# Hybrid decoder trunk on 8 cores: attention and cross heads issued one block ahead, first K and q from undivided x, last tile in halves

### What does this kernel compute?

```python
def reference(x, mem, positions, norm_g, w_in, ...):       # x (4, 4096, 1024), mem (4, 256, 1024)
    h = rmsnorm(x, norm_g)
    q, k, v, g_attn, u_conv, g_conv, q_cross, g_cross, merge = split(h @ w_in)
    a = sliding_window_attention(q, k, v, positions, sinks)   # 8 q heads, 2 kv heads, window 128, ALiBi
    y_attn = (a * silu(g_attn)) @ w_o_attn
    c = conformer_conv(u_conv, ...)                           # GLU, causal depthwise conv 31, LayerNorm, swish
    y_conv = (c * silu(g_conv)) @ w_pw + b_pw
    m = memory_cross_attention(q_cross, rmsnorm(mem, mem_norm_g) @ w_mem_kv)   # 4 heads, 256 memory tokens
    y_cross = (m * silu(g_cross)) @ w_o_cross
    g = sigmoid(merge)                                        # three gates of 1024 channels
    x = x + (g[0] * y_attn + g[1] * y_conv + g[2] * y_cross) @ w_out
    return rmsnorm(x, final_norm_g)
```

### What was edited?

In the first stage K and q of blocks 0 and 1 are products of `xg` = x * gain, and rstd is multiplied in when PSUM is read; the sums of squares run between those of K. Squares of later blocks are written into the space of h, a block or more ahead, and no longer into two small buffers. Attention issues the scores of `B+1` before `attend(B)`, with two sets of exponentials; the GLU of block 0 follows attention. The cross heads issue the scores of `H+1` before the products of `H`; all but one merge item follow the cross heads. x comes in pieces of one to two chunks, w_q and w_ga in four pieces of columns. For the last four output tiles the factor is made on ScalarE, and the last tile is added, scaled and stored in two halves, by the queue of SyncE.

```diff
+            def raw_k_and_stats(bi, kb, sb):
+                banks.open(e, ("ss", bi), sb, "rln", 1 if bi == 0 else 3)
+                banks.open(e, ("k", bi), kb, "k", bi + 1)
+                for kc in range(KC):
+                    e.wait_ge(S("xg"), 8 * bi + kc + 1)
...
+                    k = e.matmul(bank(kb), lhsT=w_k[:, kc, :], rhs=xg[:, kc, :], start=kc == 0, stop=kc == KC - 1)
...
+                    s = e.matmul(bank(sb), lhsT=ones_bf, rhs=sqx[bi][:, kc, :], start=kc == 0, stop=kc == KC - 1)
+                s.then_inc(S("bank%d" % sb), 1)
+            def raw_q(bi, c, b):
+                if bi == 0:
+                    e.wait_ge(S("w_q%d" % c), 16)
+                project(("q", bi, c), b, "q", 4 * bi + c + 1, w_q, c, xg)
             e.wait_ge(S("ones"), 1)
-            stats(0, [(0, 0, 128), (1, 128, 640)])
-            k_unit(0)
-            v_unit(0)
-            halo_unit()
-            for c in range(4):
-                q_unit(0, c)
+            raw_k_and_stats(0, 6, 0)
+            for c, b in ((0, 7), (1, 1), (2, 2)):
+                raw_q(0, c, b)
+            raw_q(0, 3, 3)
+            halo_stats(0)
+            v_unit(0, 4)
+            halo_unit(5)
+            scores(0)
+            scores(1)
             for c in range(4):
                 ga_unit(0, c)
...
+            attend(0)
+            scores(2)
+            attend(1)
+            scores(3)
+            attend(2)
+            attend(3)
+            raw_k_and_stats(1, 0, 1)
+            for c, b in ((0, 2), (1, 3), (2, 6), (3, 7)):
+                raw_q(1, c, b)
+            scores(4)
+            v_unit(1, 6)
+            for B in range(4, 16):
...
+                elif bl == 1:
+                    scores(B + 1)
+                    if n < NTG:
+                        k_unit(n)
+                        v_unit(n, side())
...
+                    attend(B)
...
-            for H in range(4 * NTG):
+            for H in range(16):
                 tg, hd = H // 4, H % 4
-                cross_scores(H)
-                if H > 0:
-                    cross_attend(H - 1)
...
+                if H == 14:
+                    merge_item(0)
+                if H + 1 < 16:
+                    cross_scores(H + 1)
...
+                cross_attend(H)
             def exps(B):
                 for kcb in range(2):
                     for g in range(2):
-                        if B > 0 and kcb == 0 and g == 0:
-                            e.wait_ge(*banks.full(("o", B - 1)))
+                        if B > 1 and kcb == 0 and g == 0:
+                            e.wait_ge(*banks.full(("o", B - 2)))
...
+            for t in range(12, 15):
                 squares(t)
+                e.wait_ge(S("ssq"), t + 1)
+                act(msq[:, t:t + 1], ssq[:, t:t + 1], AF.Ln, bias=epsT[:, 0:1], scale=1.0 / D_MODEL).then_inc(S("zln"), 1)
+                e.wait_ge(S("zln"), t - 11)
+                act(rsf[:, t:t + 1], msq[:, t:t + 1], AF.Exp, scale=-0.5).then_inc(S("rsfA"), 1)
...
+            def raw(bi, p):
+                k0, k1 = pieces[bi][p]
+                e.wait_ge(S("x%d_%d" % (bi, p)), 16)
...
+                for kc in range(k0, k1):
+                    ts(xg[:, kc, :], xs[bi][:, kc, :], col(C_GX + kc), ALU.mult).then_inc(S("xg"), 1)
+            def q_scaled(bi, c):
+                e.wait_ge(*banks.full(("q", bi, c)))
+                tt(qT[bi][:, c, :], bank(banks.place["q", bi, c][0]), rstd[bi][:, 0:TG], ALU.mult).then_inc(S("q"), 1)
...
+            for nh in range(2):
+                half = zbuf[15][:, nh * TG:(nh + 1) * TG]
+                e.wait_ge(*banks.full(("z", 15, nh)))
+                tt(half, bank(z_banks(15) + nh), half, ALU.add).then_inc(S("z"), 1)
...
+            ts(zbuf[15][:, TG:], zg[:, TG:], rsf[:, 15:16], ALU.mult).then_inc(S("rowB"), 1)
...
-            e.wait_ge(S("xs0_3"), 16)
-            load("w_kv", w_kv, wkv_d)
-            e.wait_ge(S("xs0_7"), 16)
-            load("w_q", w_q, win_d[0])
-            e.wait_ge(S("w_q"), 16)
-            load("w_ga", w_ga, win_d[1])
+            e.wait_ge(S("x0_2"), 16)
+            for c in range(4):
+                load("w_q%d" % c, w_q[:, c], win_d[0][:, c])
+            load("w_v", w_v, wv_d)
+            for c in range(4):
+                load("w_ga%d" % c, w_ga[:, c], win_d[1][:, c])
```

More of the change, by code:

```diff
@@ L234, in build_program @@
     tmul = A.alloc([512], F32)
-    sq = [A.alloc([640], BF) for _ in range(2)]
     rstd = [A.alloc([640], F32), A.alloc([512], F32)]
     memn = A.alloc([KC, 256], BF)
[L238 to L241, removed]
+    assert A.cur <= R0 + XS, (A.cur - R0, XS)
+    A.cur = R0 + XS
+    xs = [A.alloc([KC, TG], F32)]
+    xh = A.alloc([KC, HALO], F32)
+    xs.append(A.alloc([KC, TG], F32))
+    xg = A.view(gA_off + 8192, [KC, TG], BF)
+    sqx = [hT[1], hT[1], hT[2], hT[3]]
+    sqh = A.view(hT_off + 2 * SLAB, [KC, HALO], BF)
+    rm = rstd[0][:, 0:256]
     A.cur = R0 + XS + 20480
@@ L245, in build_program @@
     dtmp = [A.alloc([128], F32) for _ in range(4)]
-    blocks = [(0, 640), (640, 1152), (1152, 1664), (1664, 2176)]
+    pieces = [[(0, 2), (2, 4), (4, 6), (6, 7), (7, 8)]] + [[(0, 2), (2, 4), (4, 6), (6, 8)]] * 3
+    piece_of = [[next(i for i, (a, b) in enumerate(ps) if a <= kc < b) for kc in range(KC)] for ps in pieces]
     inv_sqrt_d = 1.0 / math.sqrt(128.0)
@@ L261, in build_program, with H_AT, merge_banks, z_banks @@
             zview("h", 2, 0), zview("h", 2, 1), zview("c", 0), zview("x", 0)]
+    zg = zview("x", 3)
     def v3(a):
         return a.rearrange("p (a b) -> p a b", a=4)
[L267 to L273, removed]
+    def H_AT(bi, kc):
+        return 8 * bi + kc + 1
+    def merge_banks(n):
+        return ((6, 7), (0, 1), (6, 5))[n] if n < 3 else (n % 3, 3 + n % 3)
+    def z_banks(t):
+        return 6 if t < 13 else 2 * (t - 13)
     with contextlib.ExitStack() as stack:
@@ L302, in project, with stats_unit @@
                 ins.then_inc(S("bank%d" % b), 1)
-            def stats(bi, pieces):
-                for b, lo, hi in pieces:
-                    banks.open(e, ("ss", bi, lo), b, "rln", {0: 1 if lo == 0 else 2}.get(bi, bi + 2))
+            def stats_unit(bi, b):
+                banks.open(e, ("ss", bi), b, "rln", bi + 2)
                 for kc in range(KC):
+                    e.wait_ge(S("sqP"), 8 * (bi - 1) + kc + 1)
+                    ins = e.matmul(bank(b), lhsT=ones_bf, rhs=sqx[bi][:, kc, :], start=kc == 0, stop=kc == KC - 1)
+                ins.then_inc(S("bank%d" % b), 1)
@@ L309, in stats @@
                     if bi == 0:
-                        e.wait_ge(S("sqA"), kc + 1)
+                        e.wait_ge(S("sqA"), piece_of[0][kc] + 1)
                     else:
[L312 to L317, removed]
@@ L535, in _ @@
                 ga_unit(0, c)
-            for B in range(4 * NTG):
+            attend(0)
[10 more added lines that the diff above has]
+            for B in range(4, 16):
                 tg, bl = B // 4, B % 4
                 n = tg + 1
[L540 to L556, removed]
+                if bl == 0:
+                    if B == 4:
+                        scores(5)
+                        stats_unit(2, 7)
+                        ga_unit(1, 0)
+                    elif B == 8:
+                        stats_unit(3, side())
+                        scores(9)
+                        ga_unit(2, 0)
+                    else:
@@ L586, in _ @@
-                attend(B)
+                        ga_unit(tg, c)
+                    turn[0] = 1
+                    attend(B)
[4 more added lines that the diff above has]
+                        v_unit(n, side())
+                    else:
+                        for hd in range(4):
+                            mem_k(hd)
+                    attend(B)
+                elif bl == 2:
+                    scores(B + 1)
+                    if n < NTG:
+                        q_unit(n, 0)
+                        q_unit(n, 1)
+                    else:
+                        mem_v(0)
+                    attend(B)
+                else:
+                    if n < NTG:
+                        q_unit(n, 2)
+                        q_unit(n, 3)
+                        attend(B)
+                        scores(B + 1)
+                    else:
+                        mem_v(1)
+                        for c in range(4):
+                            glu_halo(c)
+                        attend(B)
@@ L588, in _ @@
+            turn[0] = 2
+            for c in range(4):
+                glu(0, c)
+            for c in range(4):
+                gc_unit(0, c)
             for tg in range(NTG):
@@ L620, in _ @@
-            cross_attend(4 * NTG - 1)
-            while n < len(order):
+                if H == 14:
+                    merge_item(0)
+                if H + 1 < 16:
+                    cross_scores(H + 1)
+                if tg == 0:
+                    for k in ((0, 1), (2,), (3,), ())[hd]:
```

(192 more changed lines are left out.)

456 lines of the change are left out of this document (203 added, 253 removed).

### Where does the old version spend its time?

The page is one execution under the profiler, slowest core; times in us unless marked ns, Lnnn a source line. Parts: engine busy times, 40 slices in busy tenths (PEclk is TensorE's granted clock), DMA queues, the critical chain, the costliest instruction groups (busy, mean ns, idle before and its releaser), DMA issues.

```text
span 777.4 us, 10917 instructions; the slowest of 8 cores (775.5 to 777.4 us)
## 1 busy us (share of the span) xinstructions
PE 672.3 (86%) x3536; PEld 287.7 (37%) x3536; DVE 319.5 (41%) x495; ACT 305.9 (39%) x478; POOL 113.4 (15%) x150
## 2 busy tenths in 40 slices
PE   2586787899778499998799888999999999999984
PEld 0232232343323144443344333444444444444431
DVE  5814353443323145545433334334444444444434
ACT  4032252535566155655667674222222222222212
POOL 1324304100000000000200002111222222222212
PEclk9897898899899699999999999999999999999998
DMA  8686700180023822231199402901102200221112
GB/s 184 98 269 79 140 1 1 31 132 1 1 59 65 159 58 51 65 94 50 27 161 166 81 0 43 121 22 60 55 28 75 88 35 37 96 106 55 54 56 109
DMA packets 27702, 58.54 MB, mean 75 GB/s; under 512 B 3584, under 2 KB 17152, under 8 KB 25600
## 3 DMA queue, kind: packets, MB, share of 16 engines
q0 software_dynamic: 8912, 29.89, 21.2%
q1 hardware_dynamic: 18736, 27.95, 12.9%
HBM read 62.09 MB, written 8.39 MB: 91 GB/s over the span
## 4 chain that ended last, share of the span: by engine, by line
PE 65%; ACT 12%; DVE 7%; issue 7%; DMA 4%; POOL 2%; SPq 1%; DVEq 0%; ACTq 0%; POOLq 0%
PE psum L300 38%; PE psum L508 10%; ACT arena L636 8%; PE psum L523 7%; ACT L636 4%; DVE arena L842 4%; PE psum L447 3%; DVE arena L850 2%; DMA arena<-arena 2%; POOL arena L1147 2%; SPq L1289 1%; DMA arena<-xT 1%; DMA arena<-wkv 1%; PE psum L366 1%; PE psum L380 1%
## 5 line engine op out<-in xcount | busy, mean ns | idle before, releaser
L300 PE MATMUL psum<-arena 128*128 128x512 bf16 x1696 | 407.0, 388 | 38.0 <-ACT arena L636 24.4
L300 PEld LDWEIGHTS psum<-arena 128*128 128x128 bf16 x1696 | 164.8, 99 | 258.8 <-issue 78.3
L636 ACT ACTIVATE arena<-psum 128x512 bf16<-128x512 f32 (+1 forms) x260 | 145.2, 595 | 194.6 <-PE psum L300 178.7
L842 DVE TENSOR_TENSOR arena<-psum,arena 128x512 f32<-128x512 f32 (+2 forms) x132 | 99.8, 756 | 156.4 <-PE psum L508 58.2
L636 ACT ACTIVATE arena<-arena 128x512 f32<-128x512 f32 (+5 forms) x102 | 74.6, 732 | 146.9 <-DVE arena L842 137.8
L1147 POOL TENSOR_TENSOR arena<-arena 128x512 f32<-128x512 f32 (+4 forms) x84 | 86.5, 1041 | 276.0 <-DVE arena L850 201.7
L842 DVE TENSOR_TENSOR arena<-arena 128x512 f32<-128x512 f32 (+2 forms) x102 | 63.9, 627 | 121.5 <-ACT arena L636 113.1
L508 PE MATMUL psum<-arena 128*128 128x512 bf16 x384 | 99.4, 381 | 0.0
L636 ACT ACT_TABLE_LOAD x42 | 53.9, 1283 | 49.8 <-PE psum L300 31.3
L850 DVE SCALAR_TENSOR_TENSOR arena<-arena 128x512 bf16<-128x512 f32 (+3 forms) x64 | 55.9, 924 | 42.1 <-ACT arena L636 40.8
L636 ACT ACTIVATE arena<-psum,arena 128x512 bf16<-128x512 f32 (+4 forms) x58 | 35.1, 649 | 72.5 <-PE psum L447 30.2
(11 more groups left out here) (58 smaller groups left out, 193.1 us busy)
## 6 DMA issues: line engine op xcount, KB each, us to landing
arena<-win POOLq DMA_DIRECT2D x13, 1024.0 KB, 16.8
arena<-xtok SPq DMA_DIRECT2D x16, 512.0 KB, 6.0
out<-arena POOLq DMA_DIRECT2D x16, 512.0 KB, 3.0
arena<-arena SPq DMA_DIRECT2D x96, 67.5 KB, 2.1
arena<-xT SPq DMA_DIRECT2D x24, 256.0 KB, 10.7
arena<-wo POOLq DMA_DIRECT2D x3, 1024.0 KB, 30.0
arena<-xT SPq DMA_DIRECT2D x8, 320.0 KB, 8.3
arena<-arena SPq DMA_DIRECT2D x32, 67.4 KB, 2.1
```

Source lines behind the costliest of these rows:

```text
L300: ins = e.matmul(bank(b), lhsT=w[:, kc, c * 128:(c + 1) * 128], rhs=src[:, kc, :], start=kc == 0, stop=kc == KC - 1)
L636: return e.activation(out=out, in_=in_, func=func, **kw)
L842: return e.tensor_tensor(out=out, in0=in0, in1=in1, op=op)
```

### How fast was the old version?

| | |
|---|---|
| median of 3 runs | 778.97 us (778.49 to 779.26) |
| the profiled execution's own time | 779.21 us |
| its span on the slowest core (the eight: 775.5 to 777.4) | 777.4 us |
| TensorE busy | 672.3 us (86%) |
| VectorE, ScalarE, GpSimd busy | 319.5, 305.9, 113.4 us |
| mean granted TensorE clock, by core | 0.944 to 0.948 |
| DMA | 58.54 MB, mean 75 GB/s |

### Did it help?

The kernel now needs 5.8% less time.

The changed kernel takes 733.6 us (median of 4 runs, 732.87 to 736.5) against 779.12 us beside it: ratio 0.9423, 95% interval 0.9396 to 0.9449, so 45.5 us less. The prediction was 730 us in a range of 708 to 750.

A forecast was written before the change was run, and what follows sets the result against it. TensorE was taken to set the time where the change acts. Savings of 27 (idle), 5 (clock), 12 (opening), 3 (cross heads) and 2 (end) sum to 49 us, so about 730 us, between 708 and 750.

The forecast's parts named there:

- The time between 58 and 272 us: Attention up to the merge: TensorE idle some 48 us; half to two thirds goes, about 27 us saved.
- squares far ahead: Between 58 and 272 us: squares made early give TensorE other work in its waits; part of the 27 us.
- attention waits for its own exponentials: Between 58 and 272 us: scores one block ahead fill TensorE's waits for exponentials; part of the 27 us.
- The clock: Between 58 and 272 us: steadier work of TensorE raises the granted clock a little, some 5 us more saved.
- The opening: K held by its weights; first scores at about 38 us instead of 54, part only moved, about 12 us saved.
- The cross heads: TensorE idle 8 us of 40; one head ahead saves about 5, less about 2 for the last heads.
- The end: Addition, squares and scaling of a whole last tile run in series; halves save about 2 us.
- The way to a slower kernel: VectorE work and ScalarE queues delay scores, attention lacks the GLU filler: 787 us; slower by over 0.2% given 0.04.

### Why was the prediction right, and where its reasons were not?

**The main cause.** More than half of the 45.5 us comes from two waits that TensorE no longer has, each taken out alone in the kernel before. With full-size buffers for the squares alone it took 763.85 us instead of 778.85: the sums of squares of three token blocks took 7.3 us each, since GpSimd could make only two of eight squares ahead and made the others, 1.0 us each, while TensorE waited; they take 1.9 now. With the GLU of the first block put after attention alone (the products of the memory took its place) it took 765.83 us: the convolution had waited 10.5 us for its rearranged input, whose last transfers were issued behind two weight loads, one landing after 15.8 us instead of 2.1. In that run the loads went out 12 us ahead of the transfers and 22.6 us of projections stood ahead of the convolution; which of the two did more is not shown. With both parts the kernel took 752.87 us against 778.46, so 25.6 us less.

**The time between 58 and 272 us.** The forecast was that half to two thirds of some 48 idle microseconds would go, about 27, and 5 us of clock with them. From the first scores to the last convolution matmul the change saved 21.9 + 11.5 = 33.4 us, and TensorE's idle time there fell by 27.9 us (51.8 to 23.9). The size was right. One of the reasons was right (squares far ahead: 188.4 + 121.4 us became 174.4 + 121.6 with them alone, 13.8 us). One was wrong: that attention waits for its own exponentials, so that scores one block ahead fill the gap. With the order of scores and products put back in blocks 5 to 15 the changed kernel took 734.67 us against 733.6, no difference that the intervals show; in the kernel before, no product of exponentials had waited. The step that failed was to give a name to idle time read from tenths of busy time: they say how much, not for whom. And one reason was missing, the convolution's wait for its input, 11.7 us of the 33.4 once the squares were mended (296.0 to 284.3 us). The two parts together take away 23.1 of the 27.9 idle microseconds. The last 7.9 us of the 33.4 belong to the rest of the schedule; no run took it alone, and its cause is open. They are about 15 when one counts that the gate products of the first block, 7.1 us, came into this stretch, and only 4.8 of them are idle time; the mean granted clock from the first scores to the convolution is 0.95 in the changed kernel and 0.90 in the kernel before with both parts.

**The clock.** Some 5 us were expected. The mean granted clock of the slowest core went from 0.948 to 0.968, and the stretches of 20 us between 100 and 200 us, at 0.77 to 1.00 before, are all at 1.00. Before, the clock fell in waits such as the one ahead of the convolution: it was 0.50 (1.2 GHz) from 260 to 270 us, and so for some 5 us of the matmuls behind the wait, which ended at 265.3. What the clock gave back was not run alone. An estimate from the busy times between the first scores and the last convolution matmul: TensorE was busy 5.5 us less (258.0 to 252.5), although the 7.1 us of gate products came in and some 2 us of others left, which makes about 10 us.

**The opening.** The forecast was first scores at about 38 us instead of 54 and 12 us saved; they start at 51.8, 2.3 us earlier, and that with 7.1 us of gate products moved behind them. The step that failed took the opening to be held by weights alone. VectorE now makes gain times x ahead of K, and one such conversion took 8.7 us instead of about 0.5, beside GpSimd's 7.1 us product for the convolution's table. With that product moved behind the loads of the GLU weights the first scores start at 38.5 us and the kernel takes 728.02 us. That this meets the forecast time is luck in part. The kernel before had the same product in its opening, where TensorE waited 8.4 us for VectorE beside it. By an estimate from these traces the moved gate products (7.1 us) and the moved table product (some 7 us) make up nearly all of the 15.6 us from 54.1 to 38.5, and little is left for undivided x and the weights in pieces, which no run took alone. That 13.4 us in the opening were worth 5.6 at the end is shown in part: the product cost 3.6 us again at its new place.

By the Trainium skill (SBUF — State Buffer, "Who interferes with whom") VectorE and GpSimd share a pair of ports that one instruction holds until it ends, against VectorE instructions that use it too: tensor_scalar, copy and cast in a two-port mode, and those with both inputs in SBUF. The traces agree: 8.7 us for a conversion, which is a tensor_scalar, and 4.87 instead of 0.69 us for a product of two SBUF operands, and both ended within 0.6 us after GpSimd's product. Whether the conversion ran in a two-port mode is not shown.

**The cross heads.** 5 us less 2 were forecast. From the last convolution matmul to the last output matmul the saving is 8.0 us, nearly all of it idle time of TensorE (19.0 to 11.1 us); in the stretches from 360 to 400 us it is idle for under 1 us of 40. This term was too small. The new order in the cross heads was not run alone, so that scores one head ahead brought this is not shown.

**The end.** 2 us were forecast from the halves; 2.5 came.

**The way to a slower kernel** was that the GLU, no longer a filler (projections put between the scores and the products of a block), leaves attention bare. Blocks without a filler do wait: in the kernel before with both parts, three sums of exponentials waited 5.0 us for ScalarE, and in the changed kernel the products of two bare blocks wait 5.5 us for VectorE. But the GLU was worth more in front of the convolution, and the change gave the last twelve blocks other fillers.

So the total came out within 4 us of the forecast in part by luck. By the starts of the stages the opening brought 10 us too little and the cross heads 5 too much. With the moved gate products counted where they were before, the opening lost about 5 us where 12 were forecast, and the stretch behind it brought about 40 where 32 were.

### What carries over to other kernels?

Read idle time by what ended it, not by its sum: a stage that looks like one dependence can hold two buffers that are too few, a queue of transfers and no wait at all for what the stage is named after. Put a large GpSimd product where VectorE has nothing on the path: here its length was added to the path in the opening of both kernels. A block of matmuls with no open inputs can do more directly ahead of a stage whose input comes by DMA than between others (13.0 us here), and it pays to look whether small transfers are issued behind large weight loads. Before a forecast of a start time, list what is only moved behind it.

### What did the runs show of the hardware that was not expected?

- One VectorE conversion of 128x512 took 8.67 us while GpSimd ran its 128x4096 product, against a mean of 0.52 us with that product moved; at the product's new place a VectorE product of two SBUF operands took 4.87 us instead of 0.69. The forecast had no term for this.
- Small transfers between two places in SBUF that land in 2.1 us (median) took 12.9 and 15.8 us when issued just behind two 1 MB weight loads, with the DMA engines 87% busy.
